# A second norm's sum of squares from three running sums, and its chunks made, scaled and split in one walk

### What is the reference?

```python
def rms_norm_2(x, g):
    xf = x.astype(jnp.float32)
    y = xf * lax.rsqrt(jnp.mean(xf * xf, axis=-1, keepdims=True) + EPS)
    return (y * g.astype(jnp.float32)).astype(x.dtype)
...
    for layer in range(DEPTH):
        u = rms_norm_2(h, pre_norm[layer])
        if layer % 2 == 0:
            y = even_layer(u, ...)       # retention and a gated short convolution; ends in mix @ w_out
        else:
            y = odd_layer(u, ...)        # latent attention; begins with u @ w_in
        h = h + rms_norm_2(y, post_norm[layer])
```

### What was edited?

Three sums over the chunks are gathered while the panels of `eout1` come: of `X` squared (`W[4]`), of the gained output `g*Y` squared (`W[7]`) and of their product (`W[6]`). ScalarE makes the squares, VectorE the products and the running sums. With the inverse root r of the first norm, the sum of squares of the new residual X + r*g*Y is taken as W4 + 2*r*W6 + r*r*W7, for every token: TensorE sums the three tiles over the partitions, and VectorE combines the sums in five operations on 128 x 4 elements. So the second root no longer waits for the new residual. In the walk VectorE makes the residual of chunk c + 2, scales chunk c and splits chunk c - 1, with the second root's spread in the other half of the `M0` bank. ScalarE's high part of `oin`'s third weight panel comes ahead of the second root instead of behind it.

```diff
-            def spread_roots(width, sq_tiles, free=None):
+            def spread_roots(width, sq_tiles, free=None, at=0):
...
-                    mm = pe.transpose(M0[:, tb * P:(tb + 1) * P], r[:, tb * P:(tb + 1) * P], ident)
+                    mm = pe.transpose(M0[:, at + tb * P:at + (tb + 1) * P], r[:, tb * P:(tb + 1) * P], ident)
...
-            rms(1, NX, W, total=W[1])
-
-            rms(DC, NX, W, free=lambda: pe.wait_ge(resid_ready, DC))
+            wait(pe, rope_done, n["rope"])
+            wait(pe, ret_copied, 8)
+            keep_busy(4)
+            sum_squares(1, NX, W, total=W[1])
+
+            pe.wait_ge(totals_ready, 1)
+            for s, tile in enumerate(PAIR_TOTALS):
+                for tb in range(NX // P):
+                    mm = pe.matmul(M1[:, 4 * s + tb:4 * s + tb + 1], tile[:, tb * P:(tb + 1) * P], ones[:, 0:1],
+                                   start=(s == 0 and tb == 0), stop=(s == 2 and tb == NX // P - 1), skip_group_check=True)
+            mm.then_inc(pair_sums, 1)
+            n["inst"] += 1
+            spread_roots(NX, W)
+            keep_busy(6, S[:, NX:2 * NX])
+            spread_roots(NX, W, at=NX)
+            keep_busy(4, S[:, NX:2 * NX])
             big("oin", xh, xl, NX, ready=OPS["oin"])
 
             def latent_norm(p):
...
                     nc.scalar.activation(MH[:, p // 4, :], ce_z[:, 0:NX], ACT.Copy).then_inc(operand, 1)
             stage("econv", ce_out, ce_high)
             n["t"] += 8
-            stage("eout1", None, lambda p: square(p, Y[:, p, :], NX, W[0], W[1], lambda c: freed(act, GEMM["eout1"].j0 + c)), True)
+            def residual_square(c):
+                wait(act, x_added, c - 1)
+                nc.scalar.activation(W[4 if c == 0 else 5][:, 0:NX], X[:, c, 0:NX], ACT.Square).then_inc(x_square, 1)
+
+            def eout_squares(p):
+                square(p, Y[:, p, :], NX, W[0], W[1], lambda c: freed(act, GEMM["eout1"].j0 + c))
+                wait(act, gained_added, p - 1)
+                nc.scalar.activation(W[7 if p == 0 else 3][:, 0:NX], Y[:, p, :], ACT.Square,
+                                     scale=pa("post")[:, p:p + 1]).then_inc(gained_square, 1)
+                for c in ((0, 1), (2,), (3,), (4,), (5,), (6,), (7,), ())[p]:
+                    residual_square(c)
+            stage("eout1", None, eout_squares, True)
             root(NX, 1024, load=True)
             high(GEMM["oin"].j0 + 1)
-
-            rms([X[:, c, 0:NX] for c in range(DC)], NX, W, lambda c: act.wait_ge(resid_ready, c + 1))
-            root(NX, 1024)
             high(GEMM["oin"].j0 + 2)
+
+            act.wait_ge(pair_total, 1)
+            wait(act, rs_ready, n["inst"] - 1)
+            a = 12 * (n["inst"] % 2)
+            nc.scalar.activation(rootT[:, a:a + 4], stat[:, 28:32], ACT.Sqrt, bias=eps, scale=1.0 / 1024).then_inc(sd_ready, 1)
+            n["inst"] += 1
             normed_high(XH, DC, W)
 
             def oin_out(p, src, free):
...
                 dve.wait_ge(panel_done, NTH[j])
                 nc.vector.tensor_tensor(Y[:, p, :], G[b][:, 0:NX], Y[:, p, :], ALU.add).then_inc(bank_free[b], 1)
                 add_square(p, NX, W[0], W[1])
-            freed(dve, last("eout1"))
-            freed(dve, last("eout1") - 1)
-            norm_post(Y, pa("post")[:, 0:8], W)
-
-            dve.wait_ge(resid_ready, 8)
-            norm_plain([X[:, c, 0:NX] for c in range(DC)], pa("pre")[:, 8:16], W, XH, XL)
+                freed(dve, j)
+                cross = nc.vector.scalar_tensor_tensor(W[6 if p == 0 else 2][:, 0:NX], Y[:, p, :], pa("post")[:, p:p + 1], X[:, p, 0:NX],
+                                                       ALU.mult, ALU.mult)
+                link(cross)
+                if p:
+                    link(nc.vector.tensor_tensor(W[6][:, 0:NX], W[6][:, 0:NX], W[2][:, 0:NX], ALU.add))
+                    dve.wait_ge(x_square, p + 1)
+                    wait(dve, x_added, p - 1)
+                    nc.vector.tensor_tensor(W[4][:, 0:NX], W[4][:, 0:NX], W[5][:, 0:NX], ALU.add).then_inc(x_added, 1)
+                    dve.wait_ge(gained_square, p + 1)
+                    wait(dve, gained_added, p - 1)
+                    ins = nc.vector.tensor_tensor(W[7][:, 0:NX], W[7][:, 0:NX], W[3][:, 0:NX], ALU.add)
+                    ins.then_inc(gained_added if p < 7 else totals_ready, 1)
+            post_norm, pre_norm = pa("post")[:, 0:8], pa("pre")[:, 8:16]
+            first = rootT[:, 12 * (n["inst"] % 2):12 * (n["inst"] % 2) + 4]
+            total = stat[:, 28:32]
+            invert_roots(NX, W)
+            dve.wait_ge(pair_sums, 1)
+            link(nc.vector.tensor_tensor(total, M1[:, 8:12], first, ALU.mult))
+            link(nc.vector.scalar_tensor_tensor(total, M1[:, 4:8], 2.0, total, ALU.mult, ALU.add))
+            link(nc.vector.tensor_tensor(total, total, first, ALU.mult))
+            link(nc.vector.tensor_tensor(total, M1[:, 0:4], total, ALU.add))
+            nc.vector.tensor_scalar(total, total, 0.0, None, ALU.max).then_inc(pair_total, 1)
+            first = inverted(NX)
+
+            def residual(c):
+                t = W[4 + c % 2][:, 0:NX]
+                link(nc.vector.scalar_tensor_tensor(t, Y[:, c, :], post_norm[:, c:c + 1], first, ALU.mult, ALU.mult))
+                nc.vector.tensor_tensor(X[:, c, 0:NX], X[:, c, 0:NX], t, ALU.add).then_inc(resid_ready, 1)
+
+            residual(0)
+            invert_roots(NX, W)
+            residual(1)
+            inverted(NX)
+            for c in range(DC + 1):
+                if c < DC:
+                    if c >= 2:
+                        dve.wait_ge(operand_lo, n["op"])
+                    dve.wait_ge(resid_ready, c + 1)
+                    nc.vector.scalar_tensor_tensor(W[6 + c % 2][:, 0:NX], X[:, c, 0:NX], pre_norm[:, c:c + 1], M0[:, NX:2 * NX],
+                                                   ALU.mult, ALU.mult).then_inc(t_ready, 1)
+                if c + 2 < DC:
+                    residual(c + 2)
+                if c:
+                    low_operand(XL[:, c - 1, 0:NX], W[6 + (c - 1) % 2][:, 0:NX], XH[:, c - 1, 0:NX])
             norm_plain([LAT[:, c, :] for c in range(3)], pa("qa"), WL, LQH, LQL)
             norm_plain([LAT[:, c, :] for c in range(3, 5)], pa("kva"), WL, LKH, LKL)
             rope(kr[:, 0:NX])
```

More of the change, by code:

```diff
@@ L593, in build_program @@
             sem("resid_turned"), sem("resid_copied"), sem("gain_landed"), sem("token_done"))
+        x_square, x_added, gained_square, gained_added = sem("x_square"), sem("x_added"), sem("gained_square"), sem("gained_added")
+        totals_ready, pair_sums, pair_total = sem("totals_ready"), sem("pair_sums"), sem("pair_total")
         token_square, token_bias, token_root, token_out = (
@@ L668, in token_bank @@
             return ((F[:, 0:512], F[:, 512:1024], S[:, 0:512], S[:, 512:1024]), (M0[:, 0:512], M0[:, 512:1024], M1[:, 0:512], MM[:, 0:512]))[h][b]
+        PAIR_TOTALS = W[4], W[6], W[7]
         def token_resid(h, b):
```

### What did one profiled run look like?

How to read it: one execution, slowest core, us unless ns; L and a number is a source line. 1 busy time by engine, 2 the same in 40 slices (tenths; PEclk the granted TensorE clock), 3 DMA queues, 4 the chain that set the end, 5 groups by cost and what they waited for, 6 DMA issues and landing times.

```text
span 2198.1 us, 27792 instructions
## 1 busy us (share of the span) xinstructions
PE 2118.3 (96%) x10884; PEld 1750.6 (80%) x10884; DVE 1315.2 (60%) x1897; ACT 845.8 (38%) x1376; POOL 641.1 (29%) x336
## 2 busy tenths in 40 slices
PE   8998899999999999989999999999999999999998
PEld 6885688989999998864778888877788888888656
DVE  6988587777787778997765522265231444522272
ACT  4334426415244244535452222243372222334552
POOL 0000003233223233200444444454234444323402
PEclk9999999999999999999999999999999999989999
DMA  8312141243323324222434233335223333221401
GB/s 319 120 43 106 68 154 39 70 136 95 132 87 101 120 82 139 87 81 92 130 96 148 79 114 86 99 93 153 69 75 94 99 97 96 86 63 52 132 4 58
DMA packets 69521, 219.57 MB, mean 100 GB/s; under 512 B 8208, under 2 KB 15120, under 8 KB 68240
## 3 DMA queue, kind: packets, MB, share of 16 engines
q1 hardware_dynamic: 66944, 212.08, 30.1%
q10 hardware_dynamic: 2448, 5.72, 0.8%
HBM read 210.17 MB, written 2.10 MB: 97 GB/s over the span
## 4 chain that ended last, share of the span: by engine, by line
PE 80%; DVE 11%; ACT 4%; issue 3%; POOL 1%; DMA 1%; POOLq 0%; SPq 0%; DVEq 0%; ACTq 0%
PE prod L866 54%; PE prod L937 7%; PE misc L937 5%; DVE conv_acc L2643 2%; PE misc L956 1%; PE prod L1067 1%; PE prod L1147 1%; PE prod L1202 1%; PE prod L1115 1%; PE misc L1380 1%; PE misc L1054 1%; PE prod L1031 1%; PE misc L1226 1%; POOL wlo L842 1%; ACT whi L1468 1%
## 5 line engine op out<-in xcount | busy, mean ns | idle before, releaser
L842 POOL TENSOR_TENSOR wlo<-ring,whi 128x1024 fp32r<-128x1024 f32 (+4 forms) x240 | 499.8, 2083 | 1246.0 <-ACT whi L1468 1245.8
L866 PE MATMUL prod<-operand_hi,whi 128*128 128x512 f32 (+1 forms) x1416 | 507.6, 379 | 7.4 <-POOL operand_lo L811 3.2
L866 PE MATMUL prod<-operand_hi,wlo 128*128 128x512 f32 (+1 forms) x1416 | 501.0, 375 | 0.0
L866 PE MATMUL prod<-operand_lo,whi 128*128 128x512 f32 (+1 forms) x1416 | 500.6, 375 | 0.0
L1468 ACT ACTIVATE whi<-ring 128x1024 fp32r<-128x1024 f32 (+4 forms) x267 | 248.4, 930 | 498.0 <-PE prod L866 469.9
L866 PEld LDWEIGHTS prod<-operand_hi,whi 128*128 128x128 f32 x1416 | 253.7, 188 | 64.3 <-issue 7.8
L866 PEld LDWEIGHTS prod<-operand_hi,wlo 128*128 128x128 f32 x1416 | 253.3, 188 | 48.7
L866 PEld LDWEIGHTS prod<-operand_lo,whi 128*128 128x128 f32 x1416 | 253.4, 188 | 46.9
L866 PE MATMUL prod<-hidden_hi,whi 128*128 128x512 f32 (+1 forms) x528 | 188.3, 357 | 2.3 <-DVE hidden_lo L2445 0.9
L866 PE MATMUL prod<-hidden_lo,whi 128*128 128x512 f32 (+1 forms) x528 | 187.9, 356 | 0.0
L866 PE MATMUL prod<-hidden_hi,wlo 128*128 128x512 f32 (+1 forms) x528 | 186.7, 354 | 0.0
(11 more groups left out here) (431 smaller groups left out, 3668.5 us busy)
## 6 DMA issues: line engine op xcount, KB each, us to landing
ring<-in_w SPq DMA_DIRECT2D x224, 512.0 KB, 3.7
modw<-in_wmod SPq DMA_DIRECT2D x68, 512.0 KB, 3.7
ring<-in_w SPq DMA_DIRECT2D x32, 384.0 KB, 3.9
ring<-in_w SPq DMA_DIRECT2D x32, 320.0 KB, 3.0
mod_pair<-in_wpair SPq DMA_DIRECT2D x8, 1024.0 KB, 17.3
ring<-in_wmod SPq DMA_DIRECT2D x12, 512.0 KB, 4.3
dft<-in_dftx SPq DMA_DIRECT2D x8, 512.0 KB, 5.2
resid<-in_xt SPq DMA_DIRECT2D x4, 768.0 KB, 7.5
```

The source lines that it names most:

```text
L842: nc.gpsimd.tensor_tensor(wlo_of(j)[:, 0:w], ring[PLACE["panel", j] % RING][:, 0:w], whi_of(j)[:, 0:w].bitcast(F32), ALU.subtract).then_in ...
L866: mm = pe.matmul(G[b][:, t0:t0 + tn], w[:, k * P:(k + 1) * P], a[:, t0:t0 + tn], start=(i == 0 and q == 0), stop=(i == g.kc - 1 and q == 2))
```

### What were the times without the change?

| What | Value |
|---|---|
| median of 3 runs (lowest to highest) | 2204.26 us (2201.86 to 2206.04) |
| profiled execution: time, span | 2200.06 us, 2198.1 us |
| TensorE (PE) busy, share of the span | 2118.3 us, 96% |
| VectorE (DVE) busy | 1315.2 us, 60% |
| ScalarE (ACT) busy | 845.8 us, 38% |
| GpSimd (POOL) busy | 641.1 us, 29% |
| chain that ended last, by engine | PE 80%, DVE 11%, ACT 4%, issue 3% |
| 1871.00 to 1909.60 (`eout1`): PE, DVE, ACT, POOL busy; granted clock | 38.60, 17.86, 11.07, 16.76 us; 1.00 |
| 1909.60 to 1936.80 (the two norms) | 25.32, 15.75, 10.21, 4.71 us; 0.69 |
| 1936.80 to 1947.00 (operands of `oin`) | 10.11, 9.47, 4.42, 0.00 us; 1.00 |

### What was predicted before the run?

Bound: the chain from the last panel's add through two norms to the last low part. Add 1913.5, totals 1918.6, sums 1923.8, scaling 1927.5, walk's end 1946.9 against 1946.59; forecast 2203.5 us, 8 in 10 between 2198.5 and 2207.5.

### Faster or slower?

About level: a run takes 0.42% more time than it did.

| | before | after |
|---|---|---|
| median of 5 runs each (lowest to highest) | 2202.60 us (2201.83 to 2206.04) | 2211.68 us (2211.16 to 2215.37) |
| ratio, 95% interval | | 1.0042 (1.0031 to 1.0053) |
| profiled execution: time, span | | 2211.55, 2209.5 us |
| PE, DVE, ACT, POOL busy | | 2118.8 (96%), 1335.4 (60%), 849.6 (38%), 640.7 us (29%) |
| chain that ended last, by engine | | PE 78%, DVE 12%, ACT 4%, issue 3% |

The account below looks back on a forecast made before the run.

Parts of the forecast that it names:

- About 1.7 us of lag per panel, not accumulating: During the output product's panels: VectorE's four added operations per panel lag about 1.7 us behind, without the lag growing.
- near 1913.5: End of the output product: the last panel's add starts near 1913.5, after the lag and one more 2 us stall.
- the end of the last running sum: Behind the last panel's add: four more VectorE operations put the gathered totals at 1918.6.
- the first scaling at 1927.5: Second norm: root, inversion and two residual chunks after 1923.8 bring the first scaling to 1927.5, eight us earlier.
- the walk's end at 1946.9: End of the last low part: the walk ends at 1946.9 against 1946.59 before.
- The stall by GpSimd: Panels: GpSimd's weight split stretches the add of squares to 2.46 us; one more 2 us stall behind panel six.
- The rival of the prediction: GpSimd's splits fall into VectorE's waits; walk ends 4.8 us earlier, by 1941.8, 2199.5 us; faster by over 0.2% given 0.2.
- The sums on TensorE: Behind the gathered totals: 24 narrow products cost 3 us, priced at 1.02 us for eight.
- the five small operations: Behind the sums on TensorE: five small operations and another stall take 2 us, reaching 1923.8.
- The walk: After the first scaling: it also holds six chunks' residuals, 8 x 1.39 + 6 x 1.38 = 19.4 us.
- The lower clock behind the walk: After the walk: TensorE, half idle in it, may be granted a lower clock, costing up to 2 us.
- Nearly all is given back: Over the chain to the walk's end: first scaling eight us earlier, but end at 1946.9 against 1946.59.

### Why was the prediction wrong?

The prediction was 2203.5 us, between 2198.5 and 2207.5, as if the change gave back nearly all that it saves. The changed kernel took 2211.68 us against 2202.60.

**The main cause.** The change put the square of residual chunk p + 1 into ScalarE's queue behind panel p, with a wait for VectorE's running sum of the same panel, and the split of the next weight stands behind it. So the split could not start at the panel's end. GpSimd's low part of the weight came later, and as in the kernel before it started just ahead of VectorE's add of squares (by 0.47 us) and held it for 2.45 us. New is what hangs on that hold: VectorE's running sum of the residual's squares stands behind the held add, and for it waits the next square, and behind that the next split. This loop takes 6.74 us a panel where TensorE needs 5.44. The last panel's add came 43.8 us behind the first instead of 38.0, and TensorE itself was 3.7 us late, waiting for the weight's low part. With that one square moved a panel later in ScalarE's queue, and nothing else, the round is 5.53 us, and the kernel went from 2211.68 us (1.0042 of the kernel before) to 2205.33 (1.0006, interval 0.9997 to 1.0015). VectorE has the same operations in both; with the split free to start at the panel's end, the add of squares takes 1.52 us instead of 2.45. The Trainium skill, "TensorE: Matmul & The Clock Gate", in the table at its head, calls ScalarE's queue strict FIFO; the trace agrees: ScalarE sat 4.0 us in front of that square, and the weight's split, which does not need it, followed it at 0.54 us.

**"About 1.7 us of lag per panel, not accumulating" was the step that failed.** The prediction gave no reason why the lag should not accumulate, and its own rows say that it would: the panel's add and the wait behind it (0.69 and 0.92 us), the held add of squares (2.46) and four operations (2.8) make a round of 6.87 us, 1.4 more than TensorE's. That is close to the 6.74 measured. Whether the hold stays that long depends on when GpSimd starts, and so on what stands in ScalarE's queue ahead of the split, which the prediction never asked. With the square moved a panel later, or into the stage before, the lag hardly grows (rounds of 5.53 and 5.45 us); in the change it grew by 1.3 us a panel.

**The last add "near 1913.5" was mis-sized for the change, and near for the kernel with the loop opened.** Taken from the same first add, the change has it at 1915.8, and the kernel with the square moved a panel later at 1913.1. The later terms follow: the end of the last running sum was forecast at 1918.6 and came at 1922.6 in the change and 1917.9 with the square moved; the first scaling at 1927.5, and came at 1934.0 and 1928.2; the walk's end at 1946.9, and came at 1953.5 and 1947.6. So the sum describes the kernel with the loop opened to 0.7 us at each of these steps, and misses the changed one by 6.6. In part that is luck, since "not accumulating" had no reason and two errors between these steps go against each other, as the sums below show. The forecast of 2203.5 us also does not follow from the sum: an end 0.3 us later than before, with up to 2 us of clock on top, is more than the 2204.26 us of before and not less; and 1918.6 with 3 and 2 us makes 1923.6, not 1923.8.

**The stall by GpSimd was rightly foreseen.** The prediction had the panel's add of squares at 2.46 us, and one more stall of 2 us behind panel six. The Trainium skill, "SBUF — State Buffer", section "SBUF: two separate sides", says that of a VectorE operation with two SBUF inputs and a GpSimd operation that reads SBUF, the one that starts first holds a shared port pair for its whole length and blocks the other. The trace agrees: an add of 0.69 us that begins 0.47 us into a split of 2.38 takes 2.45 and ends 0.54 us behind it. What was missed is that the loop sets the moment at which the two meet: in the change the adds of panels 1 to 5 all met the split's beginning, with the square moved those of panels 2 to 5 met only its end (1.52 us). The stall behind panel six came with the loop opened (a sum of 2.83 us), but in the change it fell on the last panel's add of squares (2.42 us), behind the last add, where nothing hides it. The rival of the prediction, that the splits fall into VectorE's waits and the kernel takes 2199.5 us, did not happen: the adds stayed held.

**The sums on TensorE cost 5.28 us and not 3.** TensorE had waited 4.6 us for the last square and 0.8 us for the last running sum, and over the products the granted clock was 0.50, which is the lower of its two levels (1.2 GHz). With the residual's squares made in the stage before, the waits were 2.0 and 1.0 us and the products took 5.28 us too. In the run that gathers nothing behind panel 0 there was one wait of 0.7 us, the granted clock was 0.91 and the same 24 products took 3.02 us. The prediction took its price from eight products in 1.02 us; the row of 56 in 12.11 us beside it, at a granted clock of 0.50, would have given 5.2. Against this, the five small operations behind them took 0.95 us in the change, without the stall that was reckoned with (2 us together).

**The second root's spread waits for the products on constants.** In the change twelve of them took 4.92 us, at a granted clock of 0.56 from 1933.1 to 1938.1, and the spread stands behind them in TensorE's queue, so VectorE waited 1.74 us in front of the first scaling. With the square moved a panel later they took 3.67 us and VectorE waited 0.49. The prediction has no term for this.

**The walk was sized rightly, and is not the cause.** It took 19.41 us for a forecast of 19.4. With almost nothing gathered, the early root and the walk made the kernel faster: 2199.30 us, ratio 0.9982 (0.9972 to 0.9991), 31.95 us from the last add to the last split's end instead of 36.63. With the gathering alone, in front of the old second norm, it was slower by as much as the whole change: 2212.68 us, 1.0043 (1.0027 to 1.0060). The lower clock behind the walk, "up to 2 us", was not worked out, and the change does not show it: from the last split's end to the end of the program it took 251.6 us against 251.5. In the walk itself the granted clock was 0.81 (1.00 before).

**Why it is no gain even with the loop opened.** With the square moved a panel later the last add comes 41.1 us behind the first instead of 38.0, and the chain behind it takes 34.5 us instead of 36.6: 1.0 us more in all. Of the 3.1 us at the last add, 2.1 are the stalled sum behind panel six. Behind it, four more VectorE operations and the slow sums on TensorE eat part of what the shorter second root saves. "Nearly all is given back" holds for this kernel, and not for the one that was changed.

**What stays open.** The trace shows 6.9 us more in the stretches that the change touches; the interval of the ratio stands for 6.8 to 11.7 us. Executions of kernels with the same code ahead of the first add reached it anywhere in 5 us, so the rest is not put down to the change. Whether the gathering can be made free, so that the 4 us of the walk are kept, was not tried, nor was a second spread ahead of the products on constants.

### What carries over to other kernels?

When work is added to an engine that runs in order, look at what stands behind it in its queue, and not only whether the engine has time: ScalarE was idle for more than half of the panels' stretch, and a wait of 4 us in front of an unrelated weight split cost 6 us. Follow such a wait around the engines; if it comes back to itself, the sum of its steps is the period (6.74 us here, where ScalarE was busy for 43% of the stretch). Place a square or copy that needs another engine's result behind the point where that result is surely done, here one panel later, which cost nothing that the runs show. And take the price of a product from a row at the clock that it will have: the same 24 took 3.02 or 5.28 us.

### What did the runs show of the hardware that was not expected?

- GpSimd is held as well. With the square moved a panel later its split began 0.26 us into a sum of VectorE and took 2.69 us instead of 2.39; VectorE's add, which met only the split's end, took 1.52 instead of 0.69.
- The same 24 products of 128 x 1 in fp32 took 3.02 us where the granted clock over them was 0.91, and 5.28 us at 0.50: narrow products follow the clock too.
